# Order of weight loads, row loads and row conversions in the output stage of the second mixer

## The diff under test

SyncE: the first row load of part 1 is issued after weight piece 5, the second after piece 7 (both stood ahead of piece 2), and those of part 2 after pieces 22 and 26 (both stood ahead of piece 18). ScalarE and VectorE: at the start the rows of part 0 are converted before weight piece 2, and the last two raw copies of the input projection are interleaved with the conversions of pieces 0 and 1; between parts, all eight row conversions go ahead of the even weight piece that stood among them. The first four row conversions of a part (`x` = 0) now wait for the last `x` = 0 piece of the part before (`proj_done`) and no longer for its last tile (`yb_done`).

```diff
--- before.py
+++ after.py
@@ -634,15 +634,16 @@
             load_yb(0, 0)
             sp.wait_ge(stage_stored, 8 * 16)
             load_yb(0, 1)
-            load_yb(1, 0)
-            sp.wait_ge(proj_done, 168)
-            load_yb(1, 1)
             for m in range(2, 48):
-                if m == 18:
+                load_out(m)
+                if m == 5:
+                    load_yb(1, 0)
+                elif m == 7:
+                    sp.wait_ge(proj_done, 168)
+                    load_yb(1, 1)
+                elif m in (22, 26):
                     sp.wait_ge(yb_done, 8)
-                    for x in range(2):
-                        load_yb(2, x)
-                load_out(m)
+                    load_yb(2, (m - 22) // 4)
 
             def merge_turn(i, load, out_loads, split_before, out_done):
 
@@ -1119,7 +1120,7 @@
             turn(0, range(12, 18))
             for g in range(1, GROUPS + 1):
                 turn(g)
-            turn(GROUPS + 1, range(6))
+            turn(GROUPS + 1, range(4))
 
             def out_high(m):
 
@@ -1142,9 +1143,10 @@
 
                 x, k = n // 4, 2 * (n % 4)
                 act.wait_ge(yb_landed[x], 16 * part + 16)
-                act.wait_ge(proj_done, 168)
-                if part:
-                    act.wait_ge(yb_done, 8 * part)
+                if x:
+                    act.wait_ge(yb_done, 8 * part) if part else act.wait_ge(proj_done, 168)
+                else:
+                    act.wait_ge(proj_done, 168 + 8 * part)
                 act.activation(yb_hi[x][:, k:k + 2, :], yb_raw[part % 2][x][:, k:k + 2, :], ACT.Copy).then_inc(u_hi_ready, 1)
 
             def gate_b(h):
@@ -1152,18 +1154,19 @@
                 at = slice(h * TOK, (h + 1) * TOK)
                 act.activation(merged_f[:, at], merged_f[:, at], ACT.Sigmoid).then_inc(gsig_ready, 1)
 
-            for m in range(3):
+            for m in range(2):
                 out_high(m)
+                turn(GROUPS + 1, (4 + m,))
             for n in range(8):
                 yb_high(0, n)
+            out_high(2)
             gate_b(0)
             for i in range(3 * KD):
                 out_high(2 * i + 3) if 2 * i + 3 < 48 else None
                 if i % KD == KD - 1 and i + 1 < 3 * KD:
                     for n in range(8):
                         yb_high(i // KD + 1, n)
-                        if n == 3:
-                            out_high(2 * i + 4)
+                    out_high(2 * i + 4)
                 elif 2 * i + 4 < 48:
                     out_high(2 * i + 4)
                 if i + 1 < KD:
@@ -1702,18 +1705,18 @@
                 m = merged_f[:, h * TOK + part * SUB:h * TOK + (part + 1) * SUB]
                 dve.tensor_tensor(m, m, banks[(i + 3) % 6][:, 0:SUB], ALU.mult).then_inc(merged_b, 1)
 
-            for m in range(3):
+            for m in range(2):
                 out_low(m)
             for n in range(8):
                 yb_low(0, n)
+            out_low(2)
             for i in range(3 * KD):
                 if 2 * i + 3 < 48:
                     out_low(2 * i + 3)
                 if i % KD == KD - 1 and i + 1 < 3 * KD:
                     for n in range(8):
                         yb_low(i // KD + 1, n)
-                        if n == 3:
-                            out_low(2 * i + 4)
+                    out_low(2 * i + 4)
                 elif 2 * i + 4 < 48:
                     out_low(2 * i + 4)
                 merge_b(i)
```

## The computation

```python
proj = u @ w_in
...
y, h_new = _ssd(xh, dt, A, Bm, Cm, h0)
...
yg = yg * lax.rsqrt(jnp.mean(jnp.square(yg), -1, keepdims=True) + RMS_EPS)
y_b = (yg.reshape(b, L, D_INNER) * ssm_norm_g).astype(x.dtype) @ w_ssm_out
merged = jax.nn.sigmoid(gate_a) * y_a + jax.nn.sigmoid(gate_b) * y_b
```

## Where the time went without the edit

| | us |
|---|---|
| median of 3 runs | 2562.43 |
| lowest, highest | 2561.87, 2563.50 |
| profiled execution, span | 2561.8 |
| PE (TensorE matmul) busy in it | 2373.9 (93%) |
| DVE (VectorE) busy | 1693.4 (66%) |
| ACT (ScalarE) busy | 1219.7 (48%) |

### One profiled run, no edit

The page is one execution under the profiler, slowest core; times in us unless marked ns, Lnnn a source line. Parts: engine busy times, 40 slices in busy tenths (PEclk is TensorE's granted clock), DMA queues, the critical chain, the costliest instruction groups (busy, mean ns, idle before and its releaser), DMA issues.

```text
span 2561.8 us, 33615 instructions
## 1 busy us (share of the span) xinstructions
PE 2373.9 (93%) x13472; PEld 2032.9 (79%) x13472; DVE 1693.4 (66%) x2654; ACT 1219.7 (48%) x1517; POOL 357.9 (14%) x261
## 2 busy tenths in 40 slices
PE   4999999999999997899999999999659999999975
PEld 3979888898888887899999988855348888888852
DVE  5269889898898883342333211156758888988869
ACT  2336766866767764332000000000138778887850
POOL 1200000000000000001434411100002222222210
PEclk8899999999999998899999999999769999999987
DMA  9272233224323415544111131131349999999963
GB/s 337 98 274 63 81 89 100 78 66 114 90 63 85 119 34 173 151 132 128 45 50 50 42 116 39 27 103 66 118 155 367 378 380 382 379 385 379 368 226 149
DMA packets 284750, 414.99 MB, mean 162 GB/s; under 512 B 18573, under 2 KB 207765, under 8 KB 281485
## 3 DMA queue, kind: packets, MB, share of 16 engines
q1 hardware_dynamic: 261618, 362.19, 41.7%
q0 software_dynamic: 14048, 34.39, 3.6%
q10 hardware_dynamic: 8928, 16.26, 2.2%
HBM read 382.08 MB, written 48.14 MB: 168 GB/s over the span
## 4 chain that ended last, share of the span: by engine, by line
PE 61%; DVE 28%; ACT 5%; issue 3%; DMA 2%; SPq 0%; ACTq 0%; POOLq 0%; POOL 0%; DVEq 0%
PE bank L2121 6%; PE bank L2123 6%; PE bank L2122 6%; PE bank L2356 5%; PE bank L2402 5%; PE bank L2404 4%; PE bank L2403 4%; PE bank L2288 4%; DVE arena L1511 4%; PE bank L2263 2%; PE bank L2264 2%; PE bank L2265 2%; DVE arena L1533 2%; PE bank L2420 2%; PE bank L2423 2%
## 5 line engine op out<-in xcount | busy, mean ns | idle before, releaser
L2121 PE MATMUL bank<-u_hi,w_pairs 128*128 128x344 f32 x1344 | 448.8, 334 | 1.4 <-DVE u_lo L1413 1.4
L2122 PE MATMUL bank<-u_lo,w_pairs 128*128 128x344 f32 x1344 | 432.1, 322 | 0.0
L2123 PE MATMUL bank<-u_hi,w_pairs 128*128 128x344 f32 x1344 | 432.0, 321 | 0.0
L1847 DVE TENSOR_TENSOR we_parts<-u_whole,we_parts 128x2048 fp32r<-128x2048 f32 x129 | 295.8, 2293 | 63.0 <-ACT we_parts L1243 61.5
L2121 PEld LDWEIGHTS bank<-u_hi,w_pairs 128*128 128x128 f32 x1344 | 256.2, 191 | 12.2 <-issue 10.5
L1243 ACT ACTIVATE we_parts<-u_whole 128x2048 fp32r<-128x2048 f32 x129 | 247.5, 1919 | 37.7 <-PE bank L2420 24.7
L2122 PEld LDWEIGHTS bank<-u_lo,w_pairs 128*128 128x128 f32 x1344 | 255.7, 190 | 3.8 <-issue 3.8
L2123 PEld LDWEIGHTS bank<-u_hi,w_pairs 128*128 128x128 f32 x1344 | 255.2, 190 | 0.0
L2402 PE MATMUL bank<-we_parts,x_parts 128*128 128x512 f32 x512 | 213.8, 418 | 3.7 <-DVE we_parts L1847 1.9
L2404 PE MATMUL bank<-we_parts,x_parts 128*128 128x512 f32 x512 | 201.6, 394 | 0.0
L2403 PE MATMUL bank<-we_parts,x_parts 128*128 128x512 f32 x512 | 201.3, 393 | 0.0
(11 more groups left out here) (378 smaller groups left out, 5298.4 us busy)
## 6 DMA issues: line engine op xcount, KB each, us to landing
u_whole<-in_w_moe_dram SPq DMA_DIRECT2D x128, 1024.0 KB, 7.6
arena<-in_w_moe_dram SPq DMA_DIRECT2D x64, 1024.0 KB, 7.7
arena<-in_w_in_dram SPq DMA_DIRECT2D x88, 512.0 KB, 6.5
arena<-in_w_ada_dram SPq DMA_DIRECT2D x24, 1024.0 KB, 7.1
arena<-in_w_ssm_out_dram SPq DMA_DIRECT2D x48, 512.0 KB, 3.9
arena<-cum_dram ACTq DMA_DIRECT2D x62, 256.0 KB, 3.2
yb_dram<-arena POOLq DMA_DIRECT2D x8, 1032.0 KB, 5.2
arena<-yb_dram SPq DMA_DIRECT2D x6, 1376.0 KB, 8.6
```

The source lines that it names most:

```text
L1847: dve.tensor_tensor(w_los[v], wraw[slot], w_his[v].bitcast(F32), ALU.subtract).then_inc(wlo_ready, 1)
L2121: pe.matmul(out, hi[:, k, :], u_hi[:, k, at], start=(k == 0), stop=False)
L2122: pe.matmul(out, hi[:, k, :], u_lo[:, k, at], start=False, stop=False)
L2123: last = pe.matmul(out, lo[:, k, :], u_hi[:, k, at], start=False, stop=(k == KD - 1))
```

## Expected

TensorE was taken to bound the kernel where the change acts. Excess of 32.6 us, less 4 left at the start and 2 for late pieces, gave 26.6 us saved: 2562.4 to 2535.8 us, predicted as 2535.5, range 2530 to 2545.

## On the chip

| | before | after |
|---|---|---|
| median of 4 runs, us | 2562.15 | 2532.67 |
| lowest, highest | 2561.28, 2563.50 | 2530.89, 2536.78 |
| profiled span, us | 2561.8 | 2530.8 |
| PE busy in it | 2373.9 | 2364.9 |
| DVE, ACT busy | 1693.4, 1219.7 | 1693.1, 1219.2 |

A forecast was written before the change was run, and what follows sets the result against it.

The forecast's parts named there:

- Which waits go: Before part 0 and inside the second handover: ScalarE's waits of 7.59 and 10.37 us for weight pieces leave TensorE's path.
- Why piece 2 was late: Before part 0: the load of weight piece 2 stands in the queue behind four row loads, costing ScalarE 7.59 us.
- The third handover: Third start of a token part, 3.5 us over the steady pace: hidden by releasing the first half of rows half a tile earlier.
- What stays at the start: Start of the output stage: one handover like the third, with one raw copy, 3.5 + 0.5 = 4 us.
- Late weight pieces: Output stage: 2 us allowed for weight pieces landing late behind the four row loads, each 8.6 us to landing.
- The sum: Output stage and kernel end: 32.6 - 4 - 2 = 26.6 us saved.
- The strongest way to slower: Two weight slots without slack: four row loads each hold TensorE 8.6 us, 34 us in all, about 2568 us; slower 0.02.

## Looking back

### Why the prediction was right, and which two terms were mis-sized

The change saved 29.5 us (2562.15 to 2532.67 us, ratio 0.9886, interval 0.9874 to 0.9898). Its main cause: in the kernel before, TensorE stood 13.2 us at the start of the output stage and 9.0 us in the middle of the second start of a token part, each time because ScalarE, in its fixed order, waited for a weight piece that landed late, while the row conversions that TensorE needed stood behind that piece. With its two waits of 1.95 us for newly converted rows (the handovers at the second and the third start of a part) TensorE stood 26.1 us in the stage; after the change it has one gap, 2.2 us, and the stage takes 183.1 us instead of 213.8. Of the 30.6 us, 23.9 are such idle time, and the other 6.7 mostly matmuls that ran at the lower clock behind the gaps: the granted clock was 0.62 to 0.79 in the stretches around the three starts and is 1.00 now.

The weight pieces are counted from 0, two to an output tile and 16 to a token part. Piece 2 is the one for which the rows of the first part had to wait; piece 18 stood in the middle of the row conversions of the second part.

- **Which waits go.** The prediction said that both waits of ScalarE for a late weight piece leave TensorE's path. Right. Two trials took the cause apart. With the row loads moved alone, the kernel took 2545.1 us (17.1 less): the 9.0 us gap went, and of the 13.2 us at the start 10.1 stayed. With the conversions reordered alone, it took 2546.7 us (15.6 less): the start gap went down to 2.2 us, but TensorE then stood 2.2 us for piece 2 and 6.9 us for piece 18. So the start is won mostly by the conversion order, the second start by the load order, and only both together remove the weight waits. In stage lengths the two halves save 14.5 and 15.3 us, the whole change 30.6, so they add up; the times themselves (17.1 + 15.6 = 32.7 for 29.5) agree within their intervals.

- **Why piece 2 was late.** The prediction put this down to the four row loads ahead of it in the queue. That is the smaller part. Piece 2 was issued only at 994.97 us, 2.7 us after the end of the input projection, because its slot had to be freed by the conversion of piece 0, which came after the last raw copy. It then took 7.2 us where the median piece took 3.9. With the row loads out of its way it was still issued 2.9 us after the end of the input projection, took 4.1 us, and the gap shrank by 3.1 us of 13.2. The forecast did not suffer, as it rested on the rows going first.

- **Why an order alone does this.** ScalarE waited 7.59 and 10.37 us for a piece while rows that had landed long before lay behind it in its program. The Trainium skill says the same in "TensorE: Matmul & The Clock Gate", under "Architectural detail": ScalarE and VectorE take their work strictly in order. Here the trace agrees: the row conversions started 1 us after the start of the late piece's own conversion, never ahead of it. Piece 18 was late on two counts. SyncE issues loads in program order too and stood at the row loads ahead of it until the last tile of the first part was done, so that it was issued 9.9 us after piece 17, where 3.8 us is the steady distance. And issued right behind two row loads of 1376 KB, it was ready after 12.2 us, where the median piece landed in 3.9. The Trainium skill's "DMA: Bandwidth & Descriptors", section "Queues, rings and completion order", states that each DMA engine consumes its descriptors in ring order; those 12.2 us fit that.

- **The third handover**, the one at the start of the third token part. The prediction had it hidden by the earlier release of half of the rows. Right: with that release undone TensorE stood 1.95 us at the second and at the third start, and the kernel took 2536.7 us, 4.0 more by the medians, with overlapping intervals; with the release, the matmuls run through both starts at the steady 0.156 us each.

- **What stays at the start: 4 us were forecast.** This term was too large for the profiled run. The prediction took it from the third handover of the kernel before, 3.5 us over the steady pace, and that number holds 1.5 us of slower clock beside the gap of 1.95 us. Measured were 2.2 us of gap at the full granted clock. In two trials with this start, the one with the conversions reordered alone and the one with the release undone, the same gap was followed by 11 matmuls at the slow pace, so the right term is 2.2 us, plus 1.5 us in some executions. It is as short as that because piece 0 and piece 1 are converted between the last raw copies of the input projection: with these copies done first, the gap was 4.8 us.

- **Late weight pieces: 2 us were allowed.** Measured: none, TensorE never waited for a piece. But there was little room. The time between the end of a piece's low part on VectorE and TensorE's first matmul with it, the slack, was 4.9 us for nearly every piece before; after the change it is mostly between 0.5 and 3.8 us behind a row load or a start of a part, least for pieces 8 (0.5 us) and 23 (0.8 us):

| piece | 6 | 7 | 8 | 9 | 10 | 22 | 23 | 24 | 27 | 30 | 40 |
|---|---|---|---|---|---|---|---|---|---|---|---|
| slack after, us | 1.6 | 3.4 | 0.5 | 2.3 | 1.8 | 3.7 | 0.8 | 3.0 | 1.2 | 3.5 | 4.9 |

Piece 8 on VectorE in the kernel after (its subtraction is the `w_third` row):

```profile
1021.89 1.23 DVE L1689 TENSOR_TENSOR w_third<-arena,w_third 128x1024 fp32r<-128x1024 f32 x1 [5.47 <-ACT w_third L1140]
```

and TensorE's first matmul with it:

```profile
1023.60 0.32 PE L2266 MATMUL bank<-yb_left,w_third 128*128 128x344 f32 x1
```

It was ready at 1023.12 and used at 1023.60. The two weight slots were enough, with half a microsecond to spare. The row loads are not alone in this: piece 34, the first behind the row conversions of the third part, has 1.1 us with no row load near it (1.3 us with the conversions reordered alone), and with the row loads moved alone, where TensorE still stood at each start, no piece had less than 3.2 us. So the rows going first and the earlier start of TensorE take slack as well. That some of the kernel's runs (2530.9 to 2536.8 us) lose a little here is possible and was not traced.

- **The sum.** 26.6 us were forecast and the profile shows 30.6 for the stage. Of the 4.0 us between them the start term accounts for 1.8 (4 forecast, 2.2 measured) and the allowance for 2.0.

- **The strongest way to slower.** The prediction had the kernel at about 2568 us if each of the four row loads held TensorE for its full 8.6 us. None did. A weight piece was delayed by less than that: the slowest (piece 23, behind a row load) landed after 8.2 us, 4.3 more than the median of 3.9, and the slack took this up. That the two to four weight pieces between one row load of a part and the next are needed for it is an argument; no trial had them closer.

### What to carry to other kernels

Where an engine works in program order, put what has landed ahead of what is still to land: a wait delays everything that stands behind it, also what landed long ago. This holds for the engine that issues the loads as well. Spread large loads among the small, frequent ones as far ahead of their use as the buffers allow, and measure the slack of the small ones afterwards, since "no wait" can mean 0.5 us of room. When a gap is priced from another gap of the same kernel, take its idle time and its clock loss apart, because only the first is sure to come along.

### What the runs showed of the hardware that was not expected

After gaps of about 2 us the granted clock sometimes fell and sometimes not, with the same work around them. The six profiles hold ten gaps of 1.95 to 2.21 us in this stage, each after steady matmuls at full clock but for one, which came 5 us after an earlier slow stretch. Seven were followed by a stretch in which matmuls started every 0.29 us instead of every 0.156; three were not. From TensorE's timeline of the kernel before, 1.6 us after its third handover:

```profile
1145.65 0.49 PE L2263 MATMUL bank<-yb_left,w_third 128*128 128x344 f32 x1
1145.93 0.49 PE L2264 MATMUL bank<-yb_right,w_third 128*128 128x344 f32 x1
```

and the window over these matmuls, with a granted clock of 0.50:

```profile
1145.60:1148.50 2.90, 2.90 (x11) 2.90 (x11) 2.90 (x4) 2.90 (x5) 0.00 (x0) 0.50 0.00 0
```

One such stretch had 11 or 12 matmuls and cost about 1.5 us (an estimate: 11 times the 0.13 us between the two paces). With the rows released late, two equal gaps of 1.95 us stood in one execution: the 8 us from the first on held 38 matmuls at a granted clock of 1.00, those from the second on 30 at 0.79. The five gaps of 4.76 us and more (4.76, 6.94, 9.00, 10.12 and 13.22) were all followed by the slow pace from the first matmuls on, 11 to 21 matmuls long. The two levels of the granted clock, 0.50 and 1.00, are the 1.2 and 2.4 GHz that the Trainium skill names in "TensorE: Matmul & The Clock Gate", Part 1; the paces here are 1.9 times apart. What tells a short gap that costs 2 us from one that costs 3.5 was not settled here.
